# Decoder layer on one core: another order of the first loads and tiles, zeros multiplied at the start, squares summed on VectorE, small loads spread, empty ring slots moved

### What is the reference?

```python
z = h @ w_in[l]                      # 2048 -> 1024 (state space) + 512 (q) + 512 (kv) + 64 (rotary) + 4096 (gates)
u_ssm, c_q, c_kv, k_rope_raw, gate_logits = jnp.split(z, split_at, axis=-1)
y_ssm = s5_scan(u_ssm, ...)          # diagonal complex recurrence
glu_a, glu_b = jnp.split(jax.nn.gelu(y_ssm) @ w_glu[l], 2, axis=-1)
ssm_out = glu_a * jax.nn.sigmoid(glu_b)
q = rms_norm(c_q, q_norm_g[l]) @ w_uq[l]      # 16 heads of 128 + 64
kv = rms_norm(c_kv, kv_norm_g[l]) @ w_ukv[l]
mla_out = mla_attention(...)                  # causal, rotary parts added to the scores
mix = (g_ssm * ssm_out + g_mla * mla_out) @ w_out[l]
h = layer_norm(DEEPNORM_ALPHA * h + mix, ln1_g[l], ln1_b[l])
ffn = (jax.nn.silu(h @ w_ffn_gate[l]) * (h @ w_ffn_up[l])) @ w_ffn_down[l]
h = layer_norm(DEEPNORM_ALPHA * h + ffn, ln2_g[l], ln2_b[l])
```

### Which lines change?

The first slabs go into ring buffers 2, 3, 0 and 1: the two empty slots stand ahead of the first slab (`FRONT0 = 2`) instead of behind the last of the front. Three of the first four slabs of the stream change places in the order of loading, one of them goes ahead of the last part of `x`. TensorE multiplies a zeroed tile six times before the first transpose and three times after the fourth group; the first tile's products are split around the last two groups of transposes, and the first halves of both tiles of the first turn come ahead of the second halves. The 16 small loads of `d4` are issued two behind each of eight slabs instead of in a row. VectorE adds the squares of four latent tiles in one `tensor_reduce`, after which TensorE makes one product with the ones for each norm instead of four. ScalarE converts the first four slabs of the heads between the last copies of the front, and makes one more one-column copy at the start of each head turn.

```diff
...
 PT = PAIRS // HG
-FRONT0, FRONT_PER = 0, 4
-FRONT_TURNS, FRONT_HOLES = 9, 2
-HEAD0 = FRONT0 + FRONT_PER * FRONT_TURNS
+FRONT0, FRONT_PER, FRONT_TURNS = 2, 4, 9
+HEAD0 = FRONT_PER * FRONT_TURNS
 HEAD_PER, HEAD_HOLE = 24, 5
 GLU0 = HEAD0 + HEAD_PER * HG
 GLU_PER = 4
...
 DOWN_PER = 22
 HEAD_REAL = HEAD_PER - 1
-D_HEAD0 = HEAD0 - FRONT_HOLES
+D_HEAD0 = HEAD0 - FRONT0
 D_GLU0 = D_HEAD0 + HEAD_REAL * HG
 D_OUT0 = D_GLU0 + 32
 D_FFN0 = D_OUT0 + 32
...
         posi = at("posi", a2, [P, TOK], I32)
         ang = at("ang", a2 + 1024, [P, 3, TOK])
         squares = at("squares", a1 + 24576, [P, 8, TOK])
+        sqsum = at("sqsum", a1 + 4096, [P, 2, TOK])
         rinv = at("rinv", a2, [P, 2, TOK])
         theta = at("theta", a3 + FT * 2 * TOK * 4, [P, PAIRS])
...
         xt_psum, xt_hi, xt_lo = sem("xt_psum"), sem("xt_hi"), sem("xt_lo")
         ssm_exp, ssm_phase, ssm_trig = sem("ssm_exp"), sem("ssm_phase"), sem("ssm_trig")
         rope_phase, rope_trig = sem("rope_phase"), sem("rope_trig")
+        warm_ready, sq_sum = sem("warm_ready"), sem("sq_sum")
         sq_ready, ss_psum, rms_root, c_ready, c_hi, c_lo = (sem(n) for n in (
             "sq_ready", "ss_psum", "rms_root", "c_ready", "c_hi", "c_lo"))
         phase_ready, trig_ready, bu_psum, rotated, states_ready = (
...
                 cut = slice(n * 512, (n + 1) * 512)
                 sy.dma_start(xrow[:, :, cut], x_v[:, :, cut]).then_inc(in_x[n], 16)
-            def first_slab(s):
-                sy.dma_start(raw[:, s:s + 1, :], slabs[s:s + 1].rearrange("a p n -> p a n")
+            def first_slab(n, s):
+                sy.dma_start(raw[:, s:s + 1, :], slabs[n:n + 1].rearrange("a p n -> p a n")
                              ).then_inc(raw_ready[s], 16)
+
+            def front_load(v):
+                load(v - FRONT0, v % RING, lo_dve, v - (RING - 1))
             sy.dma_start(cst[:, 0:P], consts[:, 0:P]).then_inc(in_ident, 16)
             load_x(0)
             load_x(1)
-            first_slab(0)
+            first_slab(0, 2)
             load_x(2)
+            first_slab(2, 3)
             load_x(3)
-            first_slab(1)
+            for s in range(2):
+                sy.sem_inc(raw_ready[s], 16)
+                first_slab(1 + 2 * s, s)
             sy.dma_start(sp[:, 0:3, :], ssm).then_inc(in_ssm, 16)
             sy.dma_start(cst[:, P:C_N], consts[:, P:C_N]).then_inc(in_cst, 16)
-            first_slab(2)
-            first_slab(3)
-            load(4, 0, lo_dve, 1)
-            load(5, 1, lo_dve, 2)
+            front_load(6)
             sy.dma_start(bpar[:], ssm_b).then_inc(in_small, 16)
-            load(6, 2, lo_dve, 3)
+            front_load(7)
             sy.dma_start(cP[:], ssm_c).then_inc(in_small, 16)
+            front_load(8)
             sy.dma_start(col[:], cols).then_inc(in_small, 16)
             sy.dma_start(posi[:], pos.to_broadcast([P, TOK])).then_inc(in_small, 16)
-            for b in range(STEP):
-                for q in range(4):
+            front_load(9)
+            for n in range(8):
+                front_load(10 + n)
+                for m in (2 * n, 2 * n + 1):
+                    b, q = m // 4, m % 4
                     sy.dma_start(d4[32 * b:32 * b + 32, q, :], cols[32 * q:32 * q + 32, P_D:P_D + UT]).then_inc(in_d, 16)
-            load(7, 3, lo_dve, 4)
-            with sy.Fori(2, FRONT_TURNS - 1) as i:
+            for v in (18, 19):
+                front_load(v)
+            with sy.Fori(5, FRONT_TURNS) as i:
                 for k in range(FRONT_PER):
-                    load(i * FRONT_PER + k, k, lo_dve, i * FRONT_PER + k - (RING - 1))
-            for k in range(FRONT_PER):
-                v = (FRONT_TURNS - 1) * FRONT_PER + k
-                if k < FRONT_PER - FRONT_HOLES:
-                    load(v, k, lo_dve, v - (RING - 1))
-                else:
-                    skip(k, lo_dve, v - (RING - 1))
+                    load(i * FRONT_PER + k - FRONT0, k, lo_dve, i * FRONT_PER + k - (RING - 1))
             def shift(b):
                 return 1 if b < STEP - 1 else 0
...
                     return
                 s = (start + k) % RING
                 v = i * per + (start + k)
-                if isinstance(i, int) and i == 0 and start + k < RING:
-                    ac.wait_ge(raw_ready[s], 16)
+                if isinstance(i, int) and i == 0 and start + k < FRONT0 + RING:
+                    ac.wait_ge(raw_ready[s], 16 * ((start + k) // RING + 1))
                 else:
...
                     empty += 1
-                nc.scalar.activation(whi[:, s, :], raw[:, s, :], ACT.Copy).then_inc(hi_ready, 1 + empty)
+                first = FRONT0 if isinstance(i, int) and i == 0 and start + k == FRONT0 else 0
+                nc.scalar.activation(whi[:, s, :], raw[:, s, :], ACT.Copy).then_inc(hi_ready, 1 + empty + first)
...
                                      ps[:, 2 + k % 6, :].rearrange("p (a t) -> p a t", a=2), ACT.Copy).then_inc(xt_hi, 1)
-                if k == 3:
-                    high(0, 0, FRONT_PER, 0)
-            for k in (1, 2, 3):
-                high(0, 0, FRONT_PER, k)
+                if k in (3, 5):
+                    high(0, FRONT0, FRONT_PER, k // 2 - 1)
+            for k in (2, 3):
+                high(0, FRONT0, FRONT_PER, k)
             ac.wait_ge(in_ssm, 16)
             ac.wait_ge(in_cst, 16)
...
             def front_copy(i, e, slot):
-                ac.wait_ge(slab_used, i * 4 + 2 * e + 2)
+                ac.wait_ge(slab_used, FRONT0 + (3 + e if isinstance(i, int) and i == 0 else i * 4 + 2 * e + 2))
                 nc.scalar.activation(zT[:, bass.ds(slot, 1), :], ps[:, e:e + 1, 0:TOK], ACT.Copy).then_inc(tile_free[e], 1)
...
                 e = (m + 1) % 2
-                ac.wait_ge(slab_used, 2 * m + 20)
+                ac.wait_ge(slab_used, FRONT0 + 2 * m + 20)
                 nc.scalar.activation(ustage[:, m, :, :].rearrange("p j k -> p k j"),
                                      ps[:, e, 0:TOK].rearrange("p (k j) -> p k j", j=STEP), ACT.Copy).then_inc(tile_free[e], 1)
...
             high(6, FRONT0, FRONT_PER, RING + 3)
             u_copy(4)
             high(7, FRONT0, FRONT_PER, RING)
-            high(7, FRONT0, FRONT_PER, RING + 1, empty=FRONT_HOLES)
+            high(7, FRONT0, FRONT_PER, RING + 1)
             u_copy(5)
+            high(0, HEAD0, HEAD_PER, 0)
+            high(0, HEAD0, HEAD_PER, 1)
             u_copy(6)
-            high(8, FRONT0, FRONT_PER, RING)
+            high(0, HEAD0, HEAD_PER, 2)
             u_copy(7)
-            high(8, FRONT0, FRONT_PER, RING + 1)
-            high(8, FRONT0, FRONT_PER, RING + 2)
-            high(8, FRONT0, FRONT_PER, RING + 3)
+            high(0, HEAD0, HEAD_PER, 3)
             def trig(n, part):
                 if part == 0:
...
                             ac.wait_ge(slab_used, i * HEAD_PER + HEAD0 + 8)
                         nc.scalar.activation(vT[:, t, :], ps[:, TP + t, :], ACT.Copy).then_inc(v_ready, 1)
+                nc.scalar.activation(start[:, 7:8], cst[:, C_ONES:C_ONES + 1], ACT.Copy)
                 latent(0, qT, 0)
                 latent(0, qT, 1)
                 hp(4)
...
                 return ins
-            pe.wait_ge(in_ident, 16)
-            for k in range(8):
+            def warm(n):
+
+                for _ in range(n):
+                    mm(ps[:, 1, 0:TOK], prob[:, 0:P], prob[:, P:P + TOK], start=True, stop=True)
+
+            def turn_x(k):
                 pe.wait_ge(in_x[k // 2], 16)
                 if k >= 6:
...
                                                   xrow[:, t, kt * P:(kt + 1) * P], ident)
                 ins.then_inc(xt_psum, 1)
-            def front_half(i, e, h, empty_after=0):
-                pe.wait_ge(lo_dve, i * 4 + (2 * e + h + 1))
-
-                fold_tile(e, 2 * e + h, 0, xT, range(8 * h, 8 * h + 8), h == 0, h == 1
-                          ).then_inc(slab_used, 1 + empty_after)
+            def front_half(i, e, h):
+                v = FRONT0 + 2 * e + h
+                pe.wait_ge(lo_dve, i * 4 + (v + 1))
+                fold_tile(e, v % RING, 0, xT, range(8 * h, 8 * h + 8), h == 0, h == 1).then_inc(slab_used, 1)
             def front_turn(i):
                 for e in range(2):
...
                     front_half(i, e, 0)
                     front_half(i, e, 1)
+            pe.wait_ge(warm_ready, 1)
+            warm(6)
+            pe.wait_ge(in_ident, 16)
+            for k in range(4):
+                turn_x(k)
+            warm(3)
+            turn_x(4)
+            turn_x(5)
+
             pe.wait_ge(xt_lo, 4)
-            front_half(0, 0, 0)
+            pe.wait_ge(lo_dve, FRONT0 + 1)
+            fold_tile(0, FRONT0, 0, xT, range(0, 4), True, False)
+            turn_x(6)
+            turn_x(7)
+            fold_tile(0, FRONT0, 4, xT, range(4, 8), False, False).then_inc(slab_used, 1 + FRONT0)
+            pe.wait_ge(lo_dve, FRONT0 + 2)
```

(41 more changed lines are left out.)

### Where does the old version spend its time?

The page is one execution under the profiler, slowest core; times in us unless marked ns, Lnnn a source line. Parts: engine busy times, 40 slices in busy tenths (PEclk is TensorE's granted clock), DMA queues, the critical chain, the costliest instruction groups (busy, mean ns, idle before and its releaser), DMA issues.

```text
span 1413.9 us, 24366 instructions
## 1 busy us (share of the span) xinstructions
PE 1383.2 (98%) x8784; PEld 1247.4 (88%) x8784; DVE 890.6 (63%) x1294; ACT 655.2 (46%) x920; POOL 61.8 (4%) x31
## 2 busy tenths in 40 slices
PE   7999999999999999998999999999999999999996
PEld 7999999999999999886888888888888888888884
DVE  5677756777567676557766666666666664445445
ACT  5456546465364644335544444444444443334332
POOL 1000211202111000000000000000000000000002
PEclk9999999999999999999999999999999999999998
DMA  7646444444444677554556555555555565556562
GB/s 267 197 148 177 152 135 134 134 148 134 134 147 145 211 224 236 196 167 146 183 183 199 184 194 185 193 191 182 192 191 187 189 248 193 182 190 190 168 206 89
DMA packets 80414, 252.70 MB, mean 179 GB/s; under 512 B 17664, under 2 KB 17920, under 8 KB 80256
## 3 DMA queue, kind: packets, MB, share of 16 engines
q1 hardware_dynamic: 80384, 252.31, 54.7%
HBM read 248.08 MB, written 2.10 MB: 177 GB/s over the span
## 4 chain that ended last, share of the span: by engine, by line
PE 94%; DVE 3%; SPq 1%; DMA 1%; ACT 1%; issue 0%; ACTq 0%; DVEq 0%
PE ps L829 22%; PE ps L832 12%; PE ps L818 10%; PE ps L819 9%; PE ps L820 9%; PE ps L841 8%; PE ps L842 8%; PE ps L840 8%; PE ps L946 1%; PE ps L936 1%; PE ps L972 1%; PE ps L973 1%; DVE wlo L418 1%; SPq L298 1%; DMA xrow<-x 1%; PE ps L958 1%
## 5 line engine op out<-in xcount | busy, mean ns | idle before, releaser
L418 DVE TENSOR_TENSOR wlo<-raw,whi 128x1024 fp32r<-128x1024 f32 x438 | 532.3, 1223 | 305.5 <-ACT whi L462 304.8
L462 ACT ACTIVATE whi<-raw 128x1024 fp32r<-128x1024 f32 x454 | 478.8, 1057 | 498.5 <-PE ps L842 191.4
L829 PE MATMUL ps<-hT,whi 128*128 128x512 f32 x1408 | 489.6, 391 | 2.6 <-DVE tmp L1662 1.5
L832 PE MATMUL ps<-hT,wlo 128*128 128x256 f32 x1408 | 397.0, 282 | 0.0
L829 PEld LDWEIGHTS ps<-hT,whi 128*128 128x128 f32 x1408 | 264.2, 188 | 60.3 <-DVE hT L1644 3.1
L832 PEld LDWEIGHTS ps<-hT,wlo 128*128 128x128 f32 x1408 | 266.1, 189 | 0.0
L818 PE MATMUL ps<-xT,whi 128*128 128x256 f32 x784 | 225.2, 287 | 2.9 <-ACT zT L481 2.6
L819 PE MATMUL ps<-xT,whi 128*128 128x256 f32 x784 | 219.7, 280 | 0.0
L820 PE MATMUL ps<-xT,wlo 128*128 128x256 f32 x784 | 219.6, 280 | 0.0
L818 PEld LDWEIGHTS ps<-xT,whi 128*128 128x128 f32 x784 | 148.3, 189 | 3.9 <-issue 3.2
L819 PEld LDWEIGHTS ps<-xT,whi 128*128 128x128 f32 x784 | 148.3, 189 | 0.4
(11 more groups left out here) (238 smaller groups left out, 1531.5 us busy)
## 6 DMA issues: line engine op xcount, KB each, us to landing
raw<-slabs SPq DMA_DIRECT2D x454, 512.0 KB, 3.4
xrow<-x SPq DMA_DIRECT2D x4, 512.0 KB, 6.4
rows<-x SPq DMA_DIRECT2D x4, 512.0 KB, 5.9
gb<-ln_rows SPq DMA_DIRECT2D x4, 512.0 KB, 7.2
gb<-ln_rows SPq DMA_DIRECT2D x1, 2048.0 KB, 8.0
u<-ustage SPq DMA_DIRECT2D x16, 64.0 KB, 3.5
yb<-u SPq DMA_DIRECT2D x16, 48.0 KB, 3.1
out<-rows SPq DMA_DIRECT2D x3, 256.0 KB, 2.5
```

The costliest lines, as they stand in the source:

```text
L418: unit.tensor_tensor(wlo[:, s, :], raw[:, s, :], whi[:, s, :].bitcast(F32), ALU.subtract).then_inc(done, 1 + empty_after)
L462: nc.scalar.activation(whi[:, s, :], raw[:, s, :], ACT.Copy).then_inc(hi_ready, 1 + empty)
L829: mm(ps[:, bank, :], hi, src[:, kt].rearrange("p a t -> p (a t)"), start=(first and n == 0), stop=False)
L832: ins = mm(ps[:, bank, TOK:512], lo, src[:, kt, 0, :], start=False, stop=done)
```

### How fast was the old version?

| | before |
|---|---|
| time, median of 3 | 1413.8 us (1413.75 to 1414.63) |
| profiled execution, its own time | 1415.67 us |
| span of the profile | 1413.9 us |
| TensorE busy (matmul) | 1383.2 us, 98% |
| VectorE busy | 890.6 us, 63% |
| ScalarE busy | 655.2 us, 46% |
| GpSimd busy | 61.8 us, 4% |
| mean granted TensorE clock | 0.995 |
| chain that ended last, TensorE's share | 94% |
| HBM read | 248.08 MB |

### What was expected?

TensorE, 98% busy, was taken to bound the whole kernel. Gains of 1.3 + 4.3 + 2.7 + 1.4 = 9.7 us gave 1404.1 us, plus 0.6 for new waits: 1404.7 us, between 1402.0 and 1408.0.

### What happened to the run time?

About level: a run takes 0.42% less time than it did.

The kernel after takes 1408.28 us (median; 1407.96 to 1408.60), beside 1414.37 us (1413.75 to 1415.21) for the kernel before: ratio 0.9958, 95% interval 0.9945 to 0.9970, so 6.1 us less. One further execution of the kernel after took 2299.44 us at a mean granted clock of 0.554; it is left out of the range and the ratio (the median without it is 1408.22 us), and nothing here shows its cause. Timed once more, the kernel after took 1408.61 against 1414.95 us, ratio 0.9952 (0.9936 to 0.9969). The forecast was 1404.7 us with 1408.0 as its upper bound.

A forecast was written before the change was run, and what follows sets the result against it.

The forecast's parts named there:

- main term: Around 30 us: spreading the 16 small loads two by two gains 4.3 us (2.6 idle, 1.7 slow clock).
- The squares: Squares' products: two remain of eight, which take 3.61 us, so 2.7 us go; VectorE has room for two reductions.
- The start: Before the first tile: multiplied zeros bring full speed, transposes shrink some 3.5 us, of which 1.3 us is counted as gain.
- The head: Start of the heads: slabs converted earlier and table load drawn ahead remove a wait of 1.4 us.
- The allowance for waits: Whole kernel: 0.6 us allowed for small new waits, taking the forecast from 1404.1 to 1404.7 us.
- The path to a slower kernel: Reduction or new tile order starves TensorE some 3 us twice, each followed by half clock: 1417 us; chance of slower 0.02.

### Why was the prediction right in its main term and too high in the sum?

**The main cause of the gain.** Sixteen small loads issued in a row held SyncE's queue for 8.58 us, the next weight slab was issued at 28.3 us and came late, ScalarE waited 5.63 us for it and only then made the copy that TensorE waited for, and TensorE idled 2.6 us and then lost 1.7 us at half clock. With these loads alone spread two by two in the kernel before, the time fell from 1415.36 (1414.67 in a repeat) to 1410.60 us, 4.1 to 4.8 us of the 6.1 us that the whole change brought; the stall shrank to a wait of 0.33 us and the granted clock between 30 and 40 us rose from 0.83 to 1.00. I had put this term at 4.3 us, by the idle time plus the half clock in the trace, and that was right. The rows of the products give the same sum, divided otherwise: 2.88 us from the last start before the stall to the next, less the pace of 0.117, is 2.8 us, and the 16 intervals from 34.08 to 37.47 us at half clock took 1.5 us more than at that pace.

**The squares: the step that failed most.** I took off the six products that go, 2.7 us, and wrote that VectorE had room for the sums. The products went as counted (3.61 to 1.02 us), but with the sums put back on TensorE the kernel after took 1409.38 us, only 0.8 to 1.1 us more than its 1408.61 and 1408.28 us. These were not timed side by side, but the traces say the same: over the stretch with the squares in it, 70 to 113 us, TensorE took 43.63 us with the sums put back and 42.50 and 42.60 us without, 1.0 to 1.1 us. Most of the rest of the 2.7 us is given back in waits for VectorE, whose rows in the kernel after show why (timeline of DVE, start us, us):

```profile
68.53 2.36 DVE L421 TENSOR_TENSOR wlo<-raw,whi 128x1024 fp32r<-128x1024 f32 x2
70.81 3.95 DVE L1307 TENSOR_REDUCE sqsum<-squares 128x256 f32<-128x1024 f32 x2
74.69 4.62 DVE L421 TENSOR_TENSOR wlo<-raw,whi 128x1024 fp32r<-128x1024 f32 x4
...
88.75 1.22 DVE L421 TENSOR_TENSOR wlo<-raw,whi 128x1024 fp32r<-128x1024 f32 x1
89.88 1.75 DVE L1318 RECIPROCAL rinv<-rinv 128x256 f32<-128x256 f32 x1
91.67 1.68 DVE L1320 SCALAR_TENSOR_TENSOR zT<-zT,col,rinv 128x256 f32<-128x256 f32 x4
93.26 2.35 DVE L421 TENSOR_TENSOR wlo<-raw,whi 128x1024 fp32r<-128x1024 f32 x2
```

Between two slabs' low parts stand first 3.95 us of reductions, then 3.4 us of the norm's reciprocal and scalings, in stretches where TensorE wants a low part every 2.8 us (24 products at 0.117). TensorE waits at 75.95 and at 94.53 us, which costs 0.42 and 0.74 us from start to start; both waits vanish with the sums put back. The first is made by the reductions: with two additions in place of each (1.11 instead of 1.97 us) it vanished, and the kernel took 1407.61 us instead of 1408.61. The second stayed then: the products that were removed had covered the norm's work on VectorE. VectorE isn't later there: its low part starts 11.54 us after the first product of the squares (93.26 less 81.72), and 11.52 us with the sums put back on TensorE (92.90 less 81.38). It is TensorE that is through with the squares 2.6 us sooner. VectorE at 64% of the span said nothing of these few microseconds. On the kind of instruction, the Trainium skill, "VectorE: DVE Perf Modes", section "Rules for kernel authors", says that `tensor_reduce` runs at the basic rate only, is the slowest operation of the engine, and is worth restructuring away; the trace agrees that it is the slower one, with 1.97 us for 1024 elements a partition, read in strides of 256, against 1.22 us for a subtraction with 1024 elements in each operand.

**The start: right in mechanism, over-sized.** I read from transposes at 0.23 us each, where later ones take 0.13, that TensorE ran at half speed (1.2 instead of 2.4 GHz) though the granted clock said 1.00, and that zeros multiplied before would cure it. They did: 0.14 us each. I had let the transposes shrink by 3.5 us; by the same rows it is 3.1 (7.27 less 32 times 0.13). Without the zeros the kernel took 1409.99 us, 1.4 to 1.7 us more (0.7 to 1.0 more if each is taken against the kernel before that was timed beside it); but in the new order of loads and tiles their absence also brings a wait of 1.61 us and half clock, so that this isn't their worth in the old order. The Trainium skill, "TensorE: Matmul & The Clock Gate", section "Part 1: The HAM clock gate (the "warmup" mystery)", states that the throttled state is the default and that activity releases it; the trace agrees, with half speed after 5.78 us of idle time and full speed after 4.5 us of zeros. But the new start as a whole, zeros and order of loads and tiles, was worth 0.5 us: with no zeros, all transposes first and the old order of loads the kernel after took 1409.10 us instead of 1408.61, where I had counted 1.3. The start finishes its four slabs 1.3 us earlier, and then TensorE waits at 30 us for a low part that stands behind VectorE's setup of the recurrence; that wait costs 0.50 to 0.85 us in four traces and isn't there with the old start. An engine that comes earlier to a queue that another one fills at its own pace waits there.

**The head: right by the traces.** I had taken off a wait of 1.4 us, by converting the heads' first slabs earlier and drawing the load of ScalarE's function table ahead. From the first product of the heads to the first weight turn it is 5.76 us after and 7.35 before, 1.6 us less. The same stretch is 7.37 us with only the loads spread and 5.77 with the squares put back, so it belongs to this part of the change. The part was not run alone. ScalarE's rows between its last copy of the front and its first of the heads, before and then after, show what went:

```profile
118.51 2.95 ACT L462 ACTIVATE whi<-raw 128x1024 fp32r<-128x1024 f32 x3
121.47 1.28 ACT L589 ACT_TABLE_LOAD   x1
...
112.05 1.06 ACT L466 ACTIVATE whi<-raw 128x1024 fp32r<-128x1024 f32 x1
113.13 1.28 ACT L657 ACT_TABLE_LOAD   x1
```

The table load stands there in both. Two conversions fewer, 1.9 us, are what these rows show to be gone.

**The time outside the span.** 1.8 us of each execution lay outside the span before, 2.3 to 2.5 after. I had carried gains from span to time one to one, so 0.5 us was missing from the sum. It isn't the number of semaphores (1.8 with two more), the spread loads (1.8), the zeros, the new start or the place of the squares (a median of 2.3 to 2.4 with each undone). Which part adds it stays open.

**The sum.** By experiment, the loads gave 4.4 us (middle of 4.1 and 4.8), the squares about 1.0 and the start 0.5; by the traces, the head gave 1.6; 0.5 us went outside the span. That makes 7.0, where 6.1 and 6.3 us were measured; the remainder is within what medians of four to six executions can tell. My terms were 4.3, 2.7, 1.3 and 1.4, less 0.6 us allowed for new waits, 9.1 us. The steps that failed are therefore the squares (2.7 us counted, about 1.0 kept), the start (1.3 counted, 0.5 kept) and the time outside the span (put at nothing, 0.5). The allowance for waits was the weak point behind the first two: the waits for low parts alone cost 2.0 us from start to start, against 0.3 us for the one that stood at 75 us before. The path to a slower kernel that I had named, waits long enough to bring half clock back, did not come: the longest new wait for a low part idles 0.59 us and the granted clock stays at 1.00 through the front.

### What carries over to other kernels?

Look for small DMAs in the same issuing queue as the stream that feeds the bottleneck: 16 of them at 0.54 us each cost 4.4 us here, and the cure was only an order. When work is taken off the bottleneck engine, or it is made to arrive earlier, check whether that work was covering another engine's burst in the same few microseconds; here of 2.6 us saved in products 1.0 was kept. Price the moved work by its own kind of instruction, and count a wait from start to start, not by its idle figure.

### What did the runs show of the hardware that I had not expected?

- The same kernel before gave spans from 1411.2 to 1415.5 us in 40 executions, while nine of the kernel after stayed within 1405.6 to 1406.4. The stall explains it in part: its idle time was 2.60, 2.30 and 1.69 us in three traces (the third with two unused semaphores added), TensorE went on at 33.4 to 33.8 us in all three whenever x had come (5.78, 6.53 and 6.57 us), and half clock followed the first two but not the third. So a stall of that size costs a varying amount. The Trainium skill, "TensorE: Matmul & The Clock Gate", section "Part 1: The HAM clock gate (the "warmup" mystery)", states that the activity monitor doesn't start anew with a kernel, so that the moment of change differs from run to run; that would fit, but these traces don't show it.
- In the kernel before the granted clock read 1.00 from 5 to 14 us while transposes ran at half their later speed. In the first microseconds the pace of instructions told the clock, and the column did not.
- Where the zeros were left out, a wait of 1.61 us early on was followed by half speed (products every 0.21 us at 14 us, and here the granted clock showed it, 0.50 over 14 to 16 us), while none of the later waits of up to 0.7 us was.
